# Final norm and output with a second-pass branch behind them, quarters squared as they are added, four stores

## The edit

The final norm and output become a function `finish(p)` on ScalarE and VectorE that runs right behind the accumulation; the branch follows it. Where the second pass is taken, norm, output and stores run once more. ScalarE squares each quarter once it is added. The product with the gain for token block 1 is split: GpSimd has the first column half, VectorE the second. The outputs are written by column halves, and four stores replace two: three from SyncE's queue, one from ScalarE's. On TensorE the last expert's final two tiles of the down product go by column halves: both tiles for the first 512 columns, then both for the other 512.

```diff
@@ -73,6 +73,7 @@
 LATENT_BANKS = (4, 5, 1)
 SCORES = P + SEQ
 NORMS = 5
+GAINS = 16 * NORMS
 PERIOD = 3 * P
 PASS_SLOTS = P
 EXPERT_ROWS = 2 * PASS_SLOTS
@@ -196,6 +197,7 @@
         y_half = sem("y_half")
         xg_ready = sem("xg_ready")
         xg_last = sem("xg_last")
+        xg_last_pool = sem("xg_last_pool")
         norm_inv = sem("norm_inv")
         norm_ss = sem("norm_ss")
         norm_ms = sem("norm_ms")
@@ -365,6 +367,11 @@
                 emit(eng, it, False, False)
             emit(eng, it0 + EXPERTS - 1, False, True)
 
+        def store_out(eng, b, h, ready, count):
+
+            eng.wait_ge(ready, count)
+            eng.dma_start(out.rearrange("a (b p) d -> p (a b) d", p=P)[:, b, half_cols[h]], xn[:, b, half_cols[h]]).then_inc(out_stored, 16)
+
         block = ctx.enter_context(nc.Block())
 
 
@@ -451,17 +458,20 @@
             attn_tiles(1)
             with sp.Fori(0, EXPERTS) as e:
                 expert_tiles(e, e)
+            def store_most(p):
+                store_out(sp, 0, 0, xn_out0, 2 * p + 1)
+                store_out(sp, 1, 0, xn_out1, 2 * p + 1)
+                store_out(sp, 0, 1, xn_out0, 2 * p + 2)
+
+            store_most(0)
             sp.wait_ge(routed, 1)
             more = sp.value_load(full_i[0:1, 0:1], min_val=0, max_val=1)
             with sp.If(more == 1):
                 with sp.Fori(0, EXPERTS) as e:
                     expert_tiles(e + EXPERTS, e)
-                sp.wait_ge(x_acc, 12)
-
-            for b in range(TB):
-                sp.wait_ge((xn_out0, xn_out1)[b], 1)
-                sp.dma_start(out.rearrange("a (b p) d -> p (a b) d", p=P)[:, b, :], xn[:, b, :]).then_inc(out_stored, 16)
-            sp.wait_ge(out_stored, 16 * TB)
+                store_most(1)
+                sp.wait_ge(out_stored, 128)
+            sp.wait_ge(out_stored, 64)
 
 
         @block.gpsimd
@@ -585,6 +595,13 @@
                 for b in range(TB):
                     at = bass.IndirectOffsetOnAxis(ap=row_i[:, k, b:b + 1], axis=0)
                     pool.indirect_dma_start(out=xn[:, b, :], out_offset=None, in_=rows_dram, in_offset=at).then_inc(yg_in, 16)
+
+            def gain_of_last(p):
+
+                pool.wait_ge(x_acc, (6, 12)[p])
+                pool.wait_ge(gain_in, GAINS)
+                nc.gpsimd.tensor_tensor(xn[:, 1, half_cols[0]], x[:, 1, half_cols[0]], gain[:, half_cols[0]],
+                                        ALU.mult).then_inc(xg_last_pool, 1)
 
             pool.wait_ge(rows_ready, 1)
             pool.wait_ge(xn_ready, TB)
@@ -603,6 +620,7 @@
             pool.wait_ge(ga_done, 2)
             gather_y(0, 0, 0)
             gather_y(1, 1, 2)
+            gain_of_last(0)
             pool.wait_ge(routed, 1)
             more = pool.value_load(full_i[0:1, 0:1], min_val=0, max_val=1)
             with pool.If(more == 1):
@@ -612,8 +630,10 @@
                         store_y(it - 1)
                 store_y(2 * EXPERTS - 1)
                 pool.wait_ge(y_stored, 16 * (2 * EXPERTS - 1))
+                pool.wait_ge(out_stored, 64)
                 gather_y(0, 2, 8)
                 gather_y(1, 3, 10)
+                gain_of_last(1)
 
 
         @block.scalar
@@ -625,13 +645,13 @@
                 elif k < NORMS - 1:
                     act.wait_ge(x_updated, 4 * (k - 1) + TB * (h + 1))
                 for b in range(TB):
-                    if k == NORMS - 1:
+                    if k == NORMS - 1 and acc == 4:
                         act.wait_ge(x_acc, acc + TB * h + b + 1)
                     nc.scalar.activation(junk[:, h, b, :], x[:, b, half_cols[h]], ACT.Square,
                                          accum_out=n_ss[:, h, b:b + 1]).then_inc(norm_ss, 1)
 
-            def root(k):
-                act.wait_ge(norm_ms, k + 1)
+            def root(k, again=0):
+                act.wait_ge(norm_ms, k + 1 + again)
                 nc.scalar.activation(n_sd[:, :], n_ms[:, :], ACT.Sqrt).then_inc(norm_sd, 1)
 
             def transposed_hi(k, h):
@@ -909,6 +929,21 @@
             nc.scalar.activation(n_sd[:, :], n_ms[:, :], ACT.Silu)
             gathered_hi(0)
             passes(expert_of(0), act, 0)
+
+            def finish(p):
+
+                for h in range(2):
+                    squares(4, h, (4, 8)[p])
+                root(4, p)
+                act.wait_ge(xg_last, 1 + p)
+                act.wait_ge(xg_last_pool, 1 + p)
+                act.wait_ge(norm_inv, 5 + p)
+                for h in range(2):
+                    nc.scalar.activation(xn[:, 1, half_cols[h]], xn[:, 1, half_cols[h]], ACT.Copy,
+                                         scale=n_inv[:, 4, 1:2]).then_inc(xn_out1, 1)
+                store_out(act, 1, 1, xn_out1, 2 * p + 2)
+
+            finish(0)
             act.wait_ge(routed, 1)
             more = act.value_load(full_i[0:1, 0:1], min_val=0, max_val=1)
             with act.If(more == 1):
@@ -917,16 +952,7 @@
                 gathered_hi(EXPERTS)
                 passes(expert_of(1), act, 1)
                 act.wait_ge(x_acc, 12)
-                for h in range(2):
-                    squares(4, h, 4)
-            with act.If(more == 0):
-                for h in range(2):
-                    squares(4, h, 4)
-            root(4)
-
-            act.wait_ge(xg_last, 1)
-            act.wait_ge(norm_inv, 5)
-            nc.scalar.activation(xn[:, 1, :], xn[:, 1, :], ACT.Copy, scale=n_inv[:, 4, 1:2]).then_inc(xn_out1, 1)
+                finish(1)
 
 
         @block.vector
@@ -939,13 +965,13 @@
                 ins.then_inc(dve_step, 1)
                 dve.wait_ge(dve_step, chain[0])
 
-            def inverse_rms(k, meanwhile=None):
-                dve.wait_ge(norm_ss, 2 * TB * (k + 1))
+            def inverse_rms(k, meanwhile=None, again=0):
+                dve.wait_ge(norm_ss, 2 * TB * (k + 1 + again))
                 link(nc.vector.tensor_tensor(n_sum[:, :], n_ss[:, 0, :], n_ss[:, 1, :], ALU.add))
                 nc.vector.tensor_scalar(n_ms[:, :], n_sum[:, :], 1.0 / D, EPS, ALU.mult, ALU.add).then_inc(norm_ms, 1)
                 if meanwhile:
                     meanwhile()
-                dve.wait_ge(norm_sd, k + 1)
+                dve.wait_ge(norm_sd, k + 1 + again)
                 nc.vector.reciprocal(n_inv[:, k, :], n_sd[:, :]).then_inc(norm_inv, 1)
 
             def x_times_gain(k, h, b):
@@ -1362,7 +1388,20 @@
             gathered_lo(0)
             passes(expert_of(0), dve, 0)
             accumulate()
-            dve.wait_ge(x_acc, 8)
+
+            def finish(p):
+
+                dve.wait_ge(x_acc, (8, 12)[p])
+                dve.wait_ge(gain_in, GAINS)
+                nc.vector.tensor_tensor(xn[:, 1, half_cols[1]], x[:, 1, half_cols[1]], gain[:, half_cols[1]],
+                                        ALU.mult).then_inc(xg_last, 1)
+                inverse_rms(4, again=p)
+                dve.wait_ge(norm_inv, 5 + p)
+                for h in range(2):
+                    nc.vector.scalar_tensor_tensor(xn[:, 0, half_cols[h]], x[:, 0, half_cols[h]], n_inv[:, 4, 0:1], gain[:, half_cols[h]],
+                                                   ALU.mult, ALU.mult).then_inc(xn_out0, 1)
+
+            finish(0)
             more = dve.value_load(full_i[0:1, 0:1], min_val=0, max_val=1)
             with dve.If(more == 1):
                 for n in range(LEAD):
@@ -1372,16 +1411,7 @@
                 for k in range(2):
                     for b in range(TB):
                         add_gathered(k, gate_late, 2 + k, 8 + 2 * k, b)
-                dve.wait_ge(x_acc, 12)
-            dve.wait_ge(gain_in, 16 * NORMS)
-
-            def last_gain():
-                nc.vector.tensor_tensor(xn[:, 1, :], x[:, 1, :], gain[:, :], ALU.mult).then_inc(xg_last, 1)
-
-            inverse_rms(4, meanwhile=last_gain)
-
-            dve.wait_ge(norm_inv, 5)
-            nc.vector.scalar_tensor_tensor(xn[:, 0, :], x[:, 0, :], n_inv[:, 4, 0:1], gain[:, :], ALU.mult, ALU.mult).then_inc(xn_out0, 1)
+                finish(1)
 
 
         @block.tensor
@@ -1741,7 +1771,24 @@
                             ins = nc.tensor.transpose(ps[:, 6 + c // 4, (c % 4) * P:(c % 4 + 1) * P], hid_wide[:, c * P:(c + 1) * P], ident)
                         ins.then_inc(ht_done, 1)
 
-                    def down(j, c0, tiles, first=False, last=False, half_out=False):
+                    def down_by_columns(step):
+                        for g in range(2):
+                            cols = slice(512 * g, 512 * g + 512)
+                            for q in range(2):
+                                n = MOE + DOWN[3] + q
+                                if g == 0:
+                                    tile_ready(n, step)
+                                hi, lo = hi_of(n, D), lo_of(n, D)
+                                for k in range(2):
+                                    c = 2 * q + k
+                                    ins = product(bank(4 + g), uT_hi_flat[:, c * P:(c + 1) * P], uT_lo_flat[:, c * P:(c + 1) * P],
```

(13 more changed lines are left out.)

## The program it belongs to

```python
def rms_norm(x, g):
    xf = x.astype(jnp.float32)
    y = xf * lax.rsqrt(jnp.mean(xf * xf, axis=-1, keepdims=True) + EPS)
    return (y * g.astype(jnp.float32)).astype(x.dtype)
...
        x = x + f              # f: attention, feed-forward, or the experts' sum
    return rms_norm(x, final_norm)
```

## Where the time went without the edit

| | before |
|---|---|
| time, median of 3 runs | 1482.75 us (1482.21 to 1482.75) |
| the profiled execution's own time | 1483.03 us |
| its span in the profile | 1481.2 us |
| TensorE busy (PE) | 97% |
| VectorE busy (DVE) | 77% |
| ScalarE busy (ACT) | 66% |
| mean granted TensorE clock | 0.991 of full |

### Profiler output for the unedited kernel

One profiled execution on the slowest core, in us unless ns is written; L12 is line 12 of the kernel. 1 busy time (PEld: TensorE's weight loads), 2 busy tenths in 40 slices (PEclk: granted clock), 3 DMA queues, 4 the chain that ended last, 5 costly groups with the idle time before them and its releaser, 6 DMA issues.

```text
span 1481.2 us, 18908 instructions
## 1 busy us (share of the span) xinstructions
PE 1436.3 (97%) x6848; PEld 1189.7 (80%) x6848; DVE 1140.0 (77%) x789; ACT 972.9 (66%) x832; POOL 100.3 (7%) x132
## 2 busy tenths in 40 slices
PE   6999999999999799999999999999999999999996
PEld 5887788887887678888888888888888888888885
DVE  3577454545667689888889888888888888888996
ACT  4675444343666577777777777777777777777775
POOL 2042100000023010000000000000000000001020
PEclk9999999999999799999999999999999999999998
DMA  9824985555442389999999999999999999999992
GB/s 273 286 93 155 366 269 178 191 197 171 151 169 86 128 302 382 398 389 395 375 375 393 386 363 393 380 364 396 375 382 388 393 356 389 394 375 368 393 400 103
DMA packets 192627, 456.32 MB, mean 308 GB/s; under 512 B 7584, under 2 KB 11328, under 8 KB 192576
## 3 DMA queue, kind: packets, MB, share of 16 engines
q1 hardware_dynamic: 185344, 429.91, 79.7%
q0 software_dynamic: 7232, 25.74, 5.0%
HBM read 440.03 MB, written 15.60 MB: 308 GB/s over the span
## 4 chain that ended last, share of the span: by engine, by line
PE 92%; DVE 4%; issue 2%; ACT 1%; DMA 1%; SPq 0%; DVEq 0%; ACTq 0%
PE ps L323 29%; PE ps L325 28%; PE ps L324 28%; PE ps L1741 2%; DVE w_lo L314 1%; ACT w_hi L307 1%; DMA raw<-in_w_in 1%; PE ps L1538 1%; PE ps L1523 1%; PE ps L1506 1%; PE ps L1504 0%; PE ps L1639 0%; PE ps L1702 0%; PE ps L1693 0%; DVE x L960 0%
## 5 line engine op out<-in xcount | busy, mean ns | idle before, releaser
L314 DVE TENSOR_TENSOR w_lo<-raw,w_hi 128x2048 fp32r<-128x2048 f32 x410 | 931.2, 2279 | 242.9 <-ACT w_hi L307 242.1
L307 ACT ACTIVATE w_hi<-raw 128x2048 fp32r<-128x2048 f32 x410 | 782.3, 1908 | 402.3 <-PE ps L325 388.2
L323 PE MATMUL ps<-w_hi,xT_hi 128*128 128x512 f32 (+1 forms) x1344 | 526.9, 392 | 6.9 <-DVE w_lo L314 6.3
L325 PE MATMUL ps<-w_hi,xT_lo 128*128 128x512 f32 (+1 forms) x1344 | 521.1, 388 | 0.0
L324 PE MATMUL ps<-w_lo,xT_hi 128*128 128x512 f32 (+1 forms) x1344 | 520.6, 387 | 0.0
L323 PEld LDWEIGHTS ps<-w_hi,xT_hi 128*128 128x128 f32 x1344 | 253.2, 188 | 60.2 <-issue 7.3
L325 PEld LDWEIGHTS ps<-w_hi,xT_lo 128*128 128x128 f32 x1344 | 253.1, 188 | 52.2
L324 PEld LDWEIGHTS ps<-w_lo,xT_hi 128*128 128x128 f32 x1344 | 253.4, 189 | 49.2
L323 PE MATMUL ps<-w_hi,uT_hi 128*128 128x512 f32 (+1 forms) x600 | 234.0, 390 | 2.5 <-DVE uT_lo L1139 1.6
L325 PE MATMUL ps<-w_hi,uT_lo 128*128 128x512 f32 (+1 forms) x600 | 232.4, 387 | 0.0
L324 PE MATMUL ps<-w_lo,uT_hi 128*128 128x512 f32 (+1 forms) x600 | 232.2, 387 | 0.0
(11 more groups left out here) (185 smaller groups left out, 613.1 us busy)
## 6 DMA issues: line engine op xcount, KB each, us to landing
raw<-in_moe_w SPq DMA_DIRECT2D x336, 1024.0 KB, 7.6
raw<-in_dense_w SPq DMA_DIRECT2D x42, 1024.0 KB, 5.1
raw<-in_w_in SPq DMA_DIRECT2D x16, 1024.0 KB, 8.1
raw<-in_w_out SPq DMA_DIRECT2D x8, 1024.0 KB, 5.1
rows_dram<-v_mla POOLq DMA_DIRECT2D x8, 1024.0 KB, 19.4
k_mla<-rows_dram POOLq DMA_DIRECT2D x7, 512.0 KB, 6.5
rows_dram<-v_mla POOLq DMA_DIRECT2D x7, 512.0 KB, 7.0
raw<-in_w_uq SPq DMA_DIRECT2D x4, 576.0 KB, 6.2
```

What stands on the lines that cost most here:

```text
L307: nc.scalar.activation(w_hi[:, n % HI, 0:w], raw[:, n % RAW, 0:w], ACT.Copy).then_inc(hi_ready, 1)
L314: nc.vector.tensor_tensor(w_lo[:, n % LO, 0:w], raw[:, n % RAW, 0:w], w_hi[:, n % HI, 0:w].bitcast(F32), ALU.subtract).then_inc(lo_ready, 1)
L323: nc.tensor.matmul(out_ap, x_hi, y_hi, start=start, stop=False)
L325: return nc.tensor.matmul(out_ap, x_lo, y_hi, start=False, stop=stop)
```

## Forecast, written ahead of the run

The prediction took the serial tail behind the last weight product, with VectorE's branch in it, as what the change acts on. 3.9 less 0.45, less about 0.1, gave 3.4 us gained: 1479.3 us, range 1478.3 to 1480.6.

## On the chip

About level: a run takes 0.18% less time than it did.

The kernel with the change takes 1479.95 us (median of 20 runs) beside 1482.75 us before (20 runs): 2.8 us less, a ratio of 0.9982 with a 95% interval of 0.9976 to 0.9988. The profiled execution took 1479.94 us, its span is 1478.1 us.

What follows compares the result with a forecast made beforehand.

Steps and rivals of the forecast that it cites:

- a gain of 3.9: Serial tail from last accumulation to last output: 3.1 us instead of 7.0 once the branch moves behind the output.
- at the branch: VectorE's idle 4.06 us before the sum of squares: 0.55 us of it at the branch, 2.98 of issue.
- GpSimd's product: Gain product beside the tail: four times a 128x128 one of 0.52 us, said to fit beside it.
- VectorE's branch would end near 1477.4: Behind the output: the 4.06 us branch starts near 1473.4, ends about when stores land, and may hold some gain.
- If five engines jump during the stores: Strongest way to slower: VectorE's branch takes two and a half times 4.06 us, time about 1486 us; slower had 0.04.
- the mechanism: Behind the last weight product: moving the branch behind the output takes it out of the serial tail TensorE no longer fills.
- the term of branch and stores: After the last output: VectorE's later branch may hold some gain, smaller stores land sooner; together less about 0.1 us.
- the stall: TensorE, column halves: last tile wanted at about 1461.64, low part ready 1462.06; 0.45 us, all reaching the end.
- the forecast of 3.4: Whole kernel: 3.9 less 0.45, less about 0.1, a gain of 3.4 us.
- the case given the better odds: Whole kernel: faster by over 0.2%, chance 0.62, against 0.34 for within 0.2% and 0.04 for slower.

## Afterwards

### Why the prediction held, and which of its terms was too small

The main cause of the gain is that the branch no longer stands between the accumulation and the sum of squares. Put back ahead of the norm on VectorE, ScalarE, GpSimd and SyncE, it takes the kernel from 1479.95 to 1482.86 us, which is the time before (ratio 1.0003, interval 0.9994 to 1.0012); put back on VectorE alone, with the squares still taken as the quarters are added, 1483.68. So VectorE's branch alone is enough to undo the gain. The quarter squares, the halves, GpSimd's share and the four stores bring no net gain while it stands there.

That moving VectorE's branch alone would win the gain is not shown, and the profile before speaks against it. There ScalarE had a branch of its own and the table load behind it: it began its squares at 1470.52 and was through at 1473.07, only 0.8 us before VectorE's jump, the pause between its branch and its next row, was over (1473.87). An estimate from these two rows: moving VectorE's branch and leaving ScalarE's would have brought the sum forward by some 0.8 us, not by 3.3.

Point by point:

- *The branch held VectorE for 4.06 us, and without it the tail from the accumulation to the last output shrinks from 7.0 to 3.1 us, a gain of 3.9.* Held: 6.94 us in the profile before (1469.88 to 1476.82) and 3.04 after (1469.92 to 1472.96). One row was misread: the 0.55 us that the prediction puts "at the branch" is the load of the value `more`; the branch row has 0.06 us. The squares need no table load, and GpSimd's product took 1.27 us (2.1 estimated) and ended at 1469.96, 1.66 us before it was needed.
- *By column halves TensorE stalls about 0.45 us for the last tile's low part, and all of it reaches the end.* Held, a little larger: from the low part to the handover of the last products are 4.47 us with the halves, 3.86 before and 3.86 with the halves alone undone: 0.61 us. That kernel took 1478.89 us.
- *The branch behind the output and the smaller stores together cost about 0.1 us.* This is the term that was mis-sized: from the last output to the end are 5.14 us beside 4.38 before, 0.76 us more. It is two parts. With the branch ahead the same four stores need 3.87 us, so they are 0.5 sooner than the two large ones; with the branch behind, they need 1.27 more. Without a branch on any engine the kernel takes 1478.55 us, with 3.88 us from the last output to the end.
- *VectorE's branch would end near 1477.4, about when the stores land.* Too late by 1.4 us: VectorE read the value from 1471.6 on, while its last outputs still ran, and was through at 1476.0. What ended last was the third store of SyncE's queue, issued at 1474.7 and landed at about 1477.7, because the second took 1.87 us to issue (0.45 at most with the branch ahead, or absent on every engine). Close behind comes ScalarE's jump, at 1477.1. Taking VectorE's branch away shortens the long issue to 0.92 us and leaves the time at 1479.82, since ScalarE's jump then ends last.
- *If five engines jump during the stores and VectorE's branch takes two and a half times as long, the time is about 1486.* It did not come: VectorE's jump took 3.42 us there beside 2.98 before, and TensorE's and GpSimd's were over (1472.0 and 1469.7) before the first store at 1472.3.

So the mechanism held; the term of branch and stores came out 0.66 us larger than forecast and the stall 0.16. 3.9 less 0.61 less 0.76 is 2.5 us by the profiles, and 2.8 by the medians, beside the forecast of 3.4. The time lies in the range (1478.3 to 1480.6), but the case given the better odds, faster by over 0.2%, came out at 0.18% (0.12 to 0.24).

A branch here is not the branch instruction. It took 0.06 us, and then VectorE did nothing for 2.98 us before and 2.75 with the branch put back. Its row in the chain of waits before:

```profile
1470.83 0.06 DVEq L1367
```

The Trainium skill's page "Runtime: NRT & Kernel Launch", in Instruction fetch mechanics, has a taken branch whose target lies outside the fetched window wait for a fetch of the target's page before execution goes on. The trace agrees in form: the skipped second pass is long, and the idle time stands behind the branch with no wait that the profile shows. That a fetch fills this time is not shown by a row of its own. GpSimd skips its part of the second pass too and had its next row 0.13 us after its branch (1469.52 to 1469.66).

Open: why SyncE's second store took 1.28 to 1.87 us to issue where the branches lie behind. It is not the store on ScalarE's queue (1.39 us without it) nor three stores in a row (0.45 us at most with the branch ahead). It goes with VectorE's jump, which was under way in each of the three kernels with such an issue (the changed one, the one with the column halves undone and the one with all stores on SyncE's queue), but the jump does not explain it alone: without VectorE's branch one issue still took 0.92 us while no engine's jump was under way, and in the changed kernel the third store took 0.43 us while VectorE and ScalarE both jumped. These are single profiles. Also open: no run put ScalarE's branch back ahead alone, or moved VectorE's behind alone.

### What to carry to other kernels

A branch that skips a long block can cost its engine microseconds: here the jump alone was 2.8 to 3.6 us on VectorE and 2.4 to 3.5 us on ScalarE, and 0.1 on GpSimd. So look in the trace at what follows each engine's branch, and put the branch behind the last work of the engine whose result the others wait for, on every engine of that chain. Behind the output it was cheaper, not free (about 1.3 us here): look at which engine reaches the end last, and at how long the last stores take to issue. Reordering a product by output halves, to hand one half over sooner, brought forward the need for the last operand and cost 0.61 us here, because the second half's chain still came last.

### What the runs showed of the hardware that was not expected

- A store's issue on SyncE's queue, 0.37 to 0.45 us with VectorE's branch ahead or with no branch at all, took 1.87, 1.28 and 1.39 us where VectorE jumped while it was issued (the changed kernel, the one without column halves, the one with all stores on SyncE's queue), and 0.92 us in one without VectorE's branch. The 1.87 pushed the next store from about 1473.2 to 1474.7.
- VectorE's branch ahead with the other engines' behind gives the worst of both: from the last output to the end are 5.04 us beside 3.87 with all ahead, and the sum of squares is as late, since the two jumps then stand in the tail one after the other. The medians are 1483.68 and 1482.86 us, with intervals that overlap.
- ScalarE's branch brings two table loads of 1.28 us: the kernels with it ahead of the norm load a table ahead of the squares (1469.23 before) and again ahead of the root (1473.10), and those with it behind load neither.
- A second queue for the last store is worth at most about 0.4 us here: 1480.36 us with all four on SyncE's, 1479.95 with the last on ScalarE's. The intervals overlap; by the profiles the last output is 5.46 us from the end beside 5.14. The Trainium skill's page "DMA: Bandwidth & Descriptors", in Issuing engines are not separate DMA queues, says that stores from several engines share the DMA engines and save only the time of issuing. The size agrees with that, one issue being 0.39 to 0.45 us.
